# Hybrid attention and product-key layer on eight cores: norms by banks, tile one-hots on VectorE, four filler units at other places in the weight queue

## The chip, the cores and the metric

One Trainium2 chip; the program runs on all 8 of its cores, which don't talk to each other. The metric is the device time in microseconds of the slowest core, from launch to end. A core has TensorE (matrix products, PE in the profile), VectorE (DVE), ScalarE (ACT), GpSimd (POOL) and SyncE (SP), a software-managed SBUF, eight PSUM banks of 512 float32 values for each of 128 partitions, and 16 DMA engines.

## The reference

One layer over 512 latent tokens (an 8 x 64 grid) and 256 context tokens of width 2048, all float32. The parts that this case touches:

```python
mod = silu(c) @ w_ada + b_ada                  # 2048 x 12288; six sections
sh1, sc1, gt1, sh2, sc2, gt2 = split(mod, 6)
h = rms(x, g_pre_mix) * (1 + sc1) + sh1        # the same for the context tokens
qa, ka, va, cq, ckv, kpe, ga, gb = split(h @ w_in)
oa = neighbourhood attention(qa, ka, va)       # 16 heads x 64, window 8 x 16, and the context
ob = multi-head latent attention(cq, ckv, kpe) # 8 heads, rank 768 / 512, rotary keys
y = (sigmoid(ga) * (oa @ w_a) + sigmoid(gb) * (ob @ w_b)) @ w_out
x = x + gt1 * rms(y, g_post_mix)
h2 = rms(x, g_pre_ffn) * (1 + sc2) + sh2
# product keys: 8 heads, top 16 of 128 x 128 pairs of subkeys, so 128 experts a token
out = sum over the chosen experts e: gate_e * gelu(h2 . u[e]) * v[e]   # u, v: 16384 x 2048
x = x + gt2 * rms(out, g_post_ffn)
```

`rms(y, g)` is `y * rsqrt(mean(y * y) + 1e-6) * g` over the 2048 columns of a token.

## The kernel before

Each core computes 64 tokens (8 grid columns), and the keys and values it needs for them. A row of 2048 values of 64 tokens lies on 128 partitions in two banks: partition half h, bank j, 512 columns. So a sum over a row needs the two halves added, by a product with `halves` (`square_sum`).

**The weight queue.** SP loads all weights through one ring `w` of 16384 columns (8 MB), unit by unit in the order of the list `UNITS`. A unit is mostly 1 MB. SP waits with each unit until TensorE (`unit_done`) or VectorE (`a_used`) has used what lay in its place. `ka`, `va`, `cq`, `gate`, `qb`, `wo` and `wq` units are used by TensorE in the order of the list. `fill` units are sections 3 to 5 of `w_ada` and half of the last; VectorE adds each to a running sum (`acc`, line 677), in the order of the list too, before the step that `fill_before` names. They are spread through the list by `fillers(n)`; 56 of them go between `ckv` 6 and the end of the attention stage.

**Stages on TensorE.** `ada1` and `ckv` units; `kpe` (one unit, lines 1087 and 1088); eight `ka` blocks (line 1123) with the `qa` units (line 1035) between the last of them; eight `va` blocks (lines 1165 and 1168) with `cq`, `gate` and `qb` units between; neighbourhood attention with `gate` units; latent attention; `wa`, `wb`, `wo`; the norm in the middle; `wq`, the key scores, top-k on VectorE.

**The norm in the middle and at the end.** ScalarE squares both banks with a running sum (`row_sq`), TensorE adds the halves, ScalarE takes the root (its table of functions has to be loaded first), VectorE the reciprocal; then VectorE makes two passes over 1024 columns: bank times `rs` times `g1` (or `gate2`), and the sum with the residual. In the middle the second norm follows, with `scale2` and `shift2`. At the end one DMA stores both halves.

**The experts.** GpSimd gathers, for each of the 64 tokens of `t`, one row of `peer_u` per partition (1 MB a gather) into one of 14 slots; a slot is free when VectorE has done the dot product of its rows (line 988, two per `t`), for which TensorE spreads `h2` (line 1446). In the same loops every core works out which distinct experts its tokens chose and gives each a place in 64 tiles of 128: the side work. In it ScalarE reads tile and place of each expert (`read_places`, `ab`), GpSimd makes from them the one-hot of the place within the tile (`slot_q`, 128x128, line 359) and of the tile (`slot_a`, 128x64, line 360), ScalarE scales the second (lines 613 and 623), and TensorE adds up (`add_experts`, `add_weights`). VectorE's `value_rows`, after dot product 53, turns the sums into the list `v_idx`, which the 64 `peer_v` gathers wait for. TensorE multiplies each gathered tile with its weights (`add_rows`, line 1455); gathers of tiles without experts move nothing.

Of the kernel before, what the change touches and what calls it, by code (L numbers as in the profile page):

```python
# [73 lines left out]
UNITS += fillers(3) + [("ckv", 6)] + fillers(3) + [("ckv", 7)] + fillers(4) + [("kpe", 0)]  # L74
# [74 lines left out]
def build(nc, a):  # L149
# [70 lines left out]
    for i in range(SLOTS):  # L220
# [81 lines left out]
    with nc.Block() as block:  # L302

        @block.sync
        def _(sp):
# [12 lines left out]
            sp.wait_ge(out_ok, 1)  # L318
            sp.dma_start(a["out"], M.out[:, :, :]).then_inc(out_st, 16)
            sp.wait_ge(out_st, 16)  # L320

# [66 lines left out]
        def _(act):  # L388
# [72 lines left out]
            act.wait_ge(qz_zero, 1)  # L461
# [495 lines left out]

# [715 lines left out]
```

## Time and profile before

| | |
|---|---|
| median of 3 runs | 1120.54 us (1117.09 to 1209.88) |
| profiled execution | 1108.27 us |
| its span, slowest core (core 2) | 1106.4 us (the others 1098.9 to 1105.1) |
| busy: TensorE, VectorE, GpSimd, ScalarE | 83%, 40%, 22%, 18% |
| DMA | 358.45 MB, mean 324 GB/s |

The profile is one execution. The page has the shares above and the costliest groups of instructions; the trace behind it answers with windows (busy time of each engine in a stretch, the share of the 16 DMA engines that was busy and the GB/s), waits (who waited for whom), the timeline and the chain that ended last. The highest of the three times is one in which a part of the chip ran slower; it is not used.

### The profile page before, as it was taken

Reading aid. Unit: us, or ns where it says so; the run is one execution under the profiler, and the core shown is the slowest. Engines: PE = TensorE matmul, PEld = TensorE weight load, DVE = VectorE, ACT = ScalarE, POOL = GpSimd, SP = SyncE. Lnnn points to the kernel's source line nnn. Section 1 sums busy time; section 2 is a strip of 40 time slices with the busy share of each in tenths; the row PEclk is TensorE's granted clock in tenths of the full one; section 3 lists DMA queues with packets and bytes.
Section 4 is the critical chain, followed back from the end, with each engine's and each line's share of the span. In section 5 each row is a group of like instructions: output and inputs, shape, how many; then the busy total and the mean of one; then the engine's idle time right before and its main releaser. Section 6 shows DMA issues by size and latency. Waiting matters only on the chain.

```text
span 1106.4 us, 11581 instructions; the slowest of 8 cores (1098.9 to 1106.4 us)
## 1 busy us (share of the span) xinstructions
PE 914.4 (83%) x4398; PEld 452.0 (41%) x4398; DVE 446.5 (40%) x790; ACT 200.6 (18%) x645; POOL 243.1 (22%) x327
## 2 busy tenths in 40 slices
PE   0489999899899999999999765764578776899976
PEld 0134444454344444445575212213335654445432
DVE  3720067554233210222442001565998777900000
ACT  4211112110000000321111002021117876100000
POOL 2000000000000000000000000018968998445520
PEclk9879999999999999999999998985889999689999
DMA  8999999999998999899979999989999999999995
GB/s 264 347 337 339 337 335 339 338 333 334 345 328 287 336 307 319 270 345 342 325 255 342 344 341 335 341 287 324 339 345 324 339 341 334 307 329 340 342 326 214
DMA packets 55527, 358.45 MB, mean 324 GB/s; under 512 B 8920, under 2 KB 9960, under 8 KB 15336
## 3 DMA queue, kind: packets, MB, share of 16 engines
q1 hardware_dynamic: 34416, 236.49, 63.1%
q0 software_dynamic: 18464, 115.97, 31.0%
q10 hardware_dynamic: 2592, 5.25, 1.4%
q8 instruction: 35, 0.57, 0.2%
q14 instruction: 20, 0.16, 0.0%
HBM read 375.44 MB, written 0.52 MB: 340 GB/s over the span
## 4 chain that ended last, share of the span: by engine, by line
PE 47%; DMA 24%; POOL 12%; DVE 9%; issue 6%; ACT 1%; SPq 1%; POOLq 0%; ACTq 0%; DVEq 0%
PE ps L1035 10%; PE ps L1165 8%; POOL slot L331 7%; PE ps L1123 6%; DMA slot<-peer_v,v_idx 5%; PE ps L1076 5%; DMA w<-ka 5%; DVE slot L988 4%; DMA w<-wo 4%; POOL slot_q L359 3%; DMA x_rest<-x_restT 2%; POOL slot_a L360 2%; PE ps L1292 2%; PE ps L1322 2%; DMA w<-wq 2%
## 5 line engine op out<-in xcount | busy, mean ns | idle before, releaser
L331 POOL DMA_INDIRECT slot<-peer_u,idx x64 | 67.1, 1049 | 756.4 <-DVE idx L899 733.5
L677 DVE SCALAR_TENSOR_TENSOR acc<-w,c,acc 128x2048 f32<-128x2048 f32 x56 | 131.6, 2350 | 138.0 <-DMA w<-fill 136.8
L988 DVE SCALAR_TENSOR_TENSOR slot<-slot,ps 128x1024 f32<-128x1024 f32 x128 | 151.2, 1217 | 26.9 <-PE ps L1446 26.4
L1455 PE MATMUL ps<-slot,wz 128*64 128x512 f32 x512 | 116.5, 610 | 10.4 <-DMA slot<-peer_v,v_idx 9.7
L1446 PE MATMUL ps<-h_parts,halves_r 128*128 128x512 f32 x256 | 96.7, 491 | 21.5 <-DVE slot L988 17.4
L1123 PE MATMUL ps<-x_kv,w 128*128 128x448 f32 x256 | 99.6, 548 | 8.7 <-DMA w<-ka 8.7
L1455 PEld LDWEIGHTS ps<-slot,wz 128*64 128x64 f32 x512 | 57.6, 224 | 68.7 <-issue 46.4
L1165 PE MATMUL ps<-w,x_kv 128*128 128x512 f32 x192 | 84.4, 596 | 0.0
L1035 PE MATMUL ps<-w,h_own 128*64 128x512 f32 (+1 forms) x384 | 83.8, 579 | 0.0
L331 POOL DMA_INDIRECT slot<-peer_v,v_idx x64 | 63.7, 995 | 65.1 <-PE ps L1455 37.1
L1123 PEld LDWEIGHTS ps<-x_kv,w 128*128 128x128 f32 x256 | 48.7, 192 | 59.2 <-issue 46.5
L1446 PEld LDWEIGHTS ps<-h_parts,halves_r 128*128 128x128 f32 x256 | 47.7, 221 | 46.0 <-DVE slot L988 37.5
L1165 PEld LDWEIGHTS ps<-w,x_kv 128*128 128x128 f32 x192 | 35.8, 190 | 46.7 <-issue 45.9
L1015 DVE RECIPROCAL rs<-root 128x1 f32<-128x1 f32 x1 | 0.2, 165 | 131.4 <-ACT root L650 131.4
L1035 PE MATMUL ps<-w,yT 128*64 128x512 f32 x128 | 31.0, 604 | 18.5 <-DMA w<-wo 18.5
L1035 PEld LDWEIGHTS ps<-w,h_own 128*64 128x64 f32 x384 | 26.1, 137 | 49.1 <-issue 48.0
L1076 PE MATMUL ps<-w,x_kv 128*128 128x512 f32 x96 | 45.2, 607 | 0.9 <-DMA w<-ckv 0.9
L604 ACT ACTIVATE spare<-ps,minus 128x128 f32<-128x128 f32 x128 | 44.8, 362 | 1.9 <-PE ps L1492 1.8
L1048 PE MATMUL ps<-w,csilu 128*32 128x256 f32 x512 | 36.5, 436 | 8.9 <-DMA w<-ada 8.8
L359 POOL TENSOR_SCALAR slot_q<-place_c,ab 128x128 f32<-128x128 f32 x64 | 39.0, 610 | 1.3
L1500 PE MATMUL ps<-slot_a,slot_q 128*128 128x128 f32 x128 | 22.4, 298 | 18.0 <-ACT slot_a L613 17.7
L1035 PE MATMUL ps<-w,h2T 128*64 128x512 f32 x128 | 30.3, 621 | 4.6 <-DMA w<-wq 4.6
(294 smaller groups left out, 1069.2 us busy)
## 6 DMA issues: line engine op xcount, KB each, us to landing
w<-fill SPq DMA_DIRECT2D x56, 1024.0 KB, 14.3
w<-ada SPq DMA_DIRECT2D x32, 1024.0 KB, 21.0
w<-gate SPq DMA_DIRECT2D x32, 1024.0 KB, 11.7
w<-wo SPq DMA_DIRECT2D x16, 1024.0 KB, 22.5
w<-wq SPq DMA_DIRECT2D x16, 1024.0 KB, 21.5
w<-ka SPq DMA_DIRECT2D x8, 1024.0 KB, 15.1
w<-qa SPq DMA_DIRECT2D x8, 1024.0 KB, 15.1
w<-va SPq DMA_DIRECT2D x8, 1024.0 KB, 11.5
```

What stands on the lines that cost most here:

```text
L331: pool.indirect_dma_start(slot[n % SLOTS][:, :], None, a[src], bass.IndirectOffsetOnAxis(ap=rows, axis=0), bounds_check=last_row, oob_is_e ...
L359: pool.tensor_scalar(M.slot_q[:, i, :], M.place_c[:, 0:P], M.ab[:, t, 1:2], None, ALU.is_equal)
L604: last = act.activation(M.spare[:, i, :], ps[:, b % 2, P * i:P * i + P], ACT.Relu, bias=M.minus[:, 0:1], accum_out=M.ab[:, 2 * b + i // 2, ...
L677: dve.scalar_tensor_tensor(M.acc[:, section, :], M.w[:, PLACE[n]:PLACE[n] + SIZE["fill"]], M.c1[:, k:k + 1], M.acc[:, section, :], ALU.mul ...
L988: dve.scalar_tensor_tensor(rows, rows, 1.0, psf[:, 512 * b:512 * b + 1024], ALU.mult, ALU.mult, accum_out=M.dots[:, t, j:j + 1]).then_inc( ...
L1035: t = pe.matmul(ps[half(h), bank, 0:width], xT[:, k0 + k, :], w[:, k, h, :], start=first and k == 0, stop=last and k == n - 1)
L1048: t = pe.matmul(ps[32 * q:32 * q + 32, 7, 0:256], M.csilu[:, 2 * k:2 * k + 32], w[:, kk, 256 * q:256 * q + 256], start=(k == 0), stop=(k = ...
L1076: pe.matmul(ps[:, c, :], whole_chunk(c, k), w[:, i, :], start=(k == 0), stop=(k == KD - 1))
L1123: t = pe.matmul(ps[:, K_BANKS[b % 2], 0:NKV], w[:, k, :], M.x_kv[:, k, :], start=(k == 0), stop=(k == KD - 1))
L1165: pe.matmul(ps[:, 1 + c, :], M.x_kv[:, k, P * c:P * c + P], w[:, k - k0, :], start=(k == 0), stop=(k == KD - 1))
L1446: last = pe.matmul(ps[:, 4 + 2 * (n % BC_SLOTS) + h, :], M.halves_r[:, t:t + 1].to_broadcast([P, P]), M.h2_parts[:, 2 * j + h, :], start=T ...
L1455: last = pe.matmul(ps[half(h), j, :], M.wz[:, :, TILES[n]], slot[(OWN + n) % SLOTS][:, at:at + 512], start=(n == 0), stop=(n == OWN - 1))
```

## The change

Five edits.

- *Filler units.* One fewer ahead of `kpe`, one fewer ahead of each of `ka` 5, 6 and 7; one more ahead of `va` 1 and `va` 3, two ahead of `va` 7.
- *Norms.* ScalarE squares bank by bank, each as soon as its bank is complete; a root of `eps` ahead of it loads the table. VectorE multiplies each bank with `g1` (`gate2`) once ScalarE has read it, without waiting for the root, and takes the factor `rs` in the pass that adds the residual. `square_sum` adds two columns. In the second norm the product with `scale2` no longer waits for the root. The last pass and the store go in two halves.
- *Tile one-hots.* `slot_a` is made by VectorE at the end of its step t, for t = 20 to 51, instead of by GpSimd. TensorE now waits for GpSimd's `slot_oh` itself.
- *Semaphores.* The clearing of `qz` counts on `h_own_ok`, and `pv_ok` counts one more.
- The squares go into `h2` and `y`, which are free then, instead of `zn`.

```diff
-UNITS += fillers(3) + [("ckv", 6)] + fillers(3) + [("ckv", 7)] + fillers(4) + [("kpe", 0)]
+UNITS += fillers(3) + [("ckv", 6)] + fillers(3) + [("ckv", 7)] + fillers(3) + [("kpe", 0)]
...
-    UNITS += fillers(3) + [("ka", 5 + i), ("qa", 2 * i + 2), ("qa", 2 * i + 3)]
+    UNITS += fillers(2) + [("ka", 5 + i), ("qa", 2 * i + 2), ("qa", 2 * i + 3)]
 for i in range(4):
-    UNITS += fillers(2) + [("va", i), ("cq", 2 * i), ("cq", 2 * i + 1)]
+    UNITS += fillers(2 + i % 2) + [("va", i), ("cq", 2 * i), ("cq", 2 * i + 1)]
...
-UNITS += fillers(1) + [("va", 6), ("qb", 4), ("qb", 5), ("gate", 4), ("gate", 5)] + [("va", 7), ("gate", 6), ("gate", 7)]
+UNITS += fillers(1) + [("va", 6), ("qb", 4), ("qb", 5), ("gate", 4), ("gate", 5)] + fillers(2) + [("va", 7), ("gate", 6), ("gate", 7)]
```

```diff
 # SP
-            sp.wait_ge(out_ok, 1)
-            sp.dma_start(a["out"], M.out[:, :, :]).then_inc(out_st, 16)
-            sp.wait_ge(out_st, 16)
+            for j in range(2):
+                sp.wait_ge(out_ok, j + 1)
+                sp.dma_start(a["out"][:, j, :], M.out[:, j, :]).then_inc(out_st, 16)
+            sp.wait_ge(out_st, 32)
 # GpSimd, slot_one_hots
-                    pool.tensor_scalar(M.slot_q[:, i, :], M.place_c[:, 0:P], M.ab[:, t, 1:2], None, ALU.is_equal)
-                    last = pool.tensor_scalar(M.slot_a[:, i, 0, :], M.place_c[:, P:P + OWN], M.ab[:, t, 0:1], None, ALU.is_equal)
+                    last = pool.tensor_scalar(M.slot_q[:, i, :], M.place_c[:, 0:P], M.ab[:, t, 1:2], None, ALU.is_equal)
 # ScalarE, the end (the middle alike)
-            act.wait_ge(pv_ok, OWN)
-            act.activation(M.zn[:, :, :], ps[:, 0:2, :], ACT.Square, accum_out=M.ss[:, 3:4]).then_inc(row_sq, 1)
+            act.activation(M.root[:, 4:5], M.eps[:, 0:1], ACT.Sqrt)
+            for j in range(2):
+                act.wait_ge(pv_ok, OWN + j)
+                act.activation(M.h2[:, j, :], ps[:, j, :], ACT.Square, accum_out=M.ss[:, 3 + 2 * j:4 + 2 * j]).then_inc(row_sq, 1)
 # VectorE, the middle
+            dve.wait_ge(conv_ok, 3)
+            for j in range(2):
+                dve.wait_ge(row_sq, j + 1)
+                dve.tensor_tensor(M.zn[:, j, :], ps[:, 2 + j, :], M.g1[:, j, :], ALU.mult).then_inc(zn_ok, 1)
             dve.wait_ge(root_ok, 2)
             dve.reciprocal(M.rs[:, 1:2], M.root[:, 1:2]).then_inc(rs_ok, 1)
             dve.wait_ge(rs_ok, 2)
-            dve.wait_ge(conv_ok, 3)
-            dve.scalar_tensor_tensor(M.zn[:, :, :], ps[:, 2:4, :], M.rs[:, 1:2], M.g1[:, :, :], ALU.mult, ALU.mult).then_inc(zn_ok, 1)
-            dve.wait_ge(zn_ok, 1)
-            dve.tensor_tensor(M.x1[:, :, :], M.xo[:, :, :], M.zn[:, :, :], ALU.add).then_inc(x1_ok, 1)
+            dve.wait_ge(zn_ok, 2)
+            dve.scalar_tensor_tensor(M.x1[:, :, :], M.zn[:, :, :], M.rs[:, 1:2], M.xo[:, :, :], ALU.mult, ALU.add).then_inc(x1_ok, 1)
+            dve.wait_ge(x1_ok, 1)
+            dve.tensor_tensor(M.h2[:, :, :], M.x1[:, :, :], M.scale2[:, :, :], ALU.mult).then_inc(h2n_ok, 1)
...
 # VectorE, in the loop over t
+            def tile_one_hots(b):
+                dve.wait_ge(look_ok, b + 1)
+                if b >= TWO_RING:
+                    dve.wait_ge(w_mm, b - TWO_RING + 1)
+                for t in (2 * b, 2 * b + 1):
+                    last = dve.tensor_scalar(M.slot_a[:, t % (2 * TWO_RING), 0, :], M.place_c[:, P:P + OWN], M.ab[:, t, 0:1], None, ALU.is_equal)
+                last.then_inc(slot_oh_a, 1)
...
+                if 0 <= t - LOOK_AT - 2 < PAIR_LOOKUPS:
+                    tile_one_hots(t - LOOK_AT - 2)
 # VectorE, the end
+            dve.wait_ge(gate2_ok, 2)
+            for j in range(2):
+                dve.wait_ge(row_sq, 4 + j)
+                dve.tensor_tensor(M.zn[:, j, :], ps[:, j, :], M.gate2[:, j, :], ALU.mult).then_inc(f_n, 1)
             dve.wait_ge(root_ok, 4)
...
+            dve.wait_ge(f_n, 2)
+            for j in range(2):
+                dve.scalar_tensor_tensor(M.out[:, j, :], M.zn[:, j, :], M.rs[:, 3:4], M.x1[:, j, :], ALU.mult, ALU.add).then_inc(out_ok, 1)
 # TensorE
+            def square_sum(cols, bank):
+                for n, col in enumerate(cols):
+                    last = pe.matmul(ps[:, bank, 0:1], M.halves[:, :], M.ss[:, col:col + 1], start=n == 0, stop=n == len(cols) - 1)
+                last.then_inc(ssum_mm, 1)
...
-                last.then_inc(pv_ok, 1)
+                    if j or n == OWN - 1:
+                        last.then_inc(pv_ok, 1)
...
                 pe.wait_ge(slot_id, b + 1)
+                pe.wait_ge(slot_oh, b + 1)
```

## Rows read from the trace of the kernel before

**Rows 1.** Page of the profile: DMA share in 40 slices, in tenths.

```profile
DMA  8999999999998999899979999989999999999995
```

**Rows 2.** Windows, core 2: length; busy PE, PEld, DVE, ACT, POOL; clock, DMA share, GB/s.

```profile
164.00:300.00 136.00, 125.87 (x397) 59.76 (x398) 71.30 (x36) 14.67 (x30) 0.00 (x0) 0.99 0.99 338
300.00:450.00 150.00, 148.53 (x569) 65.52 (x567) 32.02 (x20) 10.40 (x22) 0.00 (x0) 1.00 0.92 307
450.00:603.00 153.00, 151.75 (x815) 85.21 (x816) 51.01 (x83) 27.29 (x55) 0.00 (x0) 1.00 0.94 320
603.00:720.00 117.00, 81.93 (x366) 26.29 (x364) 24.93 (x73) 8.69 (x19) 0.00 (x0) 0.96 1.00 340
840.00:940.00 100.00, 75.00 (x563) 57.93 (x562) 78.66 (x156) 73.81 (x359) 92.57 (x150) 1.00 0.99 334
940.00:970.00 30.00, 22.68 (x65) 13.56 (x65) 27.37 (x61) 5.23 (x19) 13.56 (x14) 0.72 0.92 311
```

**Rows 3.** TensorE's waits (total, times, longest), 164 to 316 us: core 2 twice, core 1.

```profile
PE ps L1123 <- DMA w<-ka: 8.7, 4, 3.2
PE ps L1087 <- DMA w<-kpe: 1.4, 1, 1.4
...
PE ps L1123 <- DMA w<-ka: 6.5, 4, 2.5
```

**Rows 4.** Page of the profile, groups of instructions: the fillers.

```profile
L677 DVE SCALAR_TENSOR_TENSOR acc<-w,c,acc 128x2048 f32<-128x2048 f32 x56 | 131.6, 2350 | 138.0 <-DMA w<-fill 136.8
```

**Rows 5.** Timeline of TensorE: start, us, instruction, idle time before it.

```profile
203.72 12.29 PE L1123 MATMUL ps<-x_kv,w 128*128 128x448 f32 x32 [3.24 <-DMA w<-ka]
...
296.28 13.99 PE L1123 MATMUL ps<-x_kv,w 128*128 128x448 f32 x32 [2.67 <-DMA w<-ka]
```

**Rows 6.** Chain that ended last: a va block and two cq units.

```profile
313.85 10.50 PE ps L1165 x24
...
326.23 2.58 PE ps L1035 x16
```

**Rows 7.** Timeline of GpSimd: a peer_u gather, the first peer_v gather.

```profile
926.57 1.07 POOL L331 DMA_INDIRECT slot<-peer_u,idx  x1 [0.16 <-issue]
...
943.39 1.07 POOL L331 DMA_INDIRECT slot<-peer_v,v_idx  x1 [5.07 <-DVE v_idx L968]
```

**Rows 8.** Instructions of four lines: nanoseconds min/median/max, first and last start.

```profile
L359 POOL TENSOR_SCALAR slot_q<-place_c,ab x64: 592/612/655, 834.9 to 937.3; 128x128 f32<-128x128 f32 x64
...
L360 POOL TENSOR_SCALAR slot_a<-place_c,ab x64: 432/437/482, 835.5 to 937.9; 128x64 f32<-128x64 f32 x64
...
L961 DVE TENSOR_SCALAR l_n<-ps x1: 217/217/217, 941.3 to 941.3; 128x64 f32<-128x64 f32 x1
...
L930 DVE TENSOR_SCALAR oh<-place_c,e x64: 267/358/742, 748.2 to 810.1; 128x128 bf16<-128x128 f32 x64
```

**Rows 9.** Timeline, all engines: the norm at the end.

```profile
1095.86 2.02 PE L1455 MATMUL ps<-slot,wz 128*64 128x512 f32 x8 [0.30 <-DMA slot<-peer_v,v_idx]
...
1097.93 1.02 ACT L648 ACTIVATE zn<-ps 128x1024 f32<-128x1024 f32 x1 [126.33 <-PE ps L1455]
...
1099.07 1.28 ACT L650 ACT_TABLE_LOAD   x1
...
1100.86 1.28 DVE L1018 SCALAR_TENSOR_TENSOR zn<-ps,rs,gate 128x1024 f32<-128x1024 f32 x1
1102.17 1.23 DVE L1020 TENSOR_TENSOR out<-x,zn 128x1024 f32<-128x1024 f32 x1
```

**Rows 10.** Timeline, ScalarE and VectorE: the second norm in the middle.

```profile
677.75 0.19 ACT L564 ACTIVATION_READ_ACCUMULATOR h<-x 128x1 f32 x1
...
679.10 1.28 DVE L836 SCALAR_TENSOR_TENSOR h<-x,rs,scale 128x1024 f32<-128x1024 f32 x1
```

**Rows 11.** Chain that ended last: the last weight unit of the queries.

```profile
699.15 20.27 DMA w<-wq
```

**Rows 12.** Waits: who for whom, us in total, times, the longest.

```profile
DVE topv L852 <- ACT sc L582: 28.7, 2, 21.3
```

More of the change, by code:

```diff
@@ L254, in build @@
          "ckvT_ready", "key_rope_swapped", "k_ready", "v_ready", "mod2_rows", "mod2_copied"))
-    (own_q, qa_t, qz_zero, qz_ok, cq_sq, ssum_mm, root_ok, rs_ok, cqn_ok, cq_t, cqT_ok, q_t, qnT_ok, qp_ok,
+    (own_q, qa_t, qz_ok, cq_sq, ssum_mm, root_ok, rs_ok, cqn_ok, cq_t, cqT_ok, q_t, qnT_ok, qp_ok,
      qp_t, qpT_ok, gate_ok, sig_ok) = (sem(n) for n in (
-         "own_queries_copied", "qa_transposed", "qz_cleared", "qz_ready", "cq_squares", "square_sums", "roots", "rs_ready", "cq_normed",
+         "own_queries_copied", "qa_transposed", "qz_ready", "cq_squares", "square_sums", "roots", "rs_ready", "cq_normed",
          "cq_transposed", "cqT_ready", "qn_transposed", "qnT_ready", "q_rope_steps",
@@ L460, in _ @@
             act.wait_ge(qa_t, 1)
-            act.wait_ge(qz_zero, 1)
+            act.wait_ge(h_own_ok, 2)
             for p in range(2):
@@ L557, in _ @@
                 last.then_inc(yT_ok, 1)
-            act.wait_ge(unit_done, done("wo", 15))
-            act.activation(M.zn[:, :, :], ps[:, 2:4, :], ACT.Square, accum_out=M.ss[:, 1:2]).then_inc(row_sq, 1)
+            act.activation(M.root[:, 5:6], M.eps[:, 0:1], ACT.Sqrt)
+            for j in range(2):
+                act.wait_ge(unit_done, done("wo", 8 * j + 7))
+                act.activation(M.h2[:, j, :], ps[:, 2 + j, :], ACT.Square, accum_out=M.ss[:, 1 + 3 * j:2 + 3 * j]).then_inc(row_sq, 1)
             act.wait_ge(ssum_mm, 2)
@@ L563, in _ @@
             act.wait_ge(x1_ok, 1)
-            act.activation(M.h2[:, :, :], M.x1[:, :, :], ACT.Square, accum_out=M.ss[:, 2:3]).then_inc(row_sq, 1)
+            act.activation(M.y[:, :, :], M.x1[:, :, :], ACT.Square, accum_out=M.ss[:, 2:3]).then_inc(row_sq, 1)
             act.wait_ge(ssum_mm, 3)
@@ L618, in slot_weights @@
                 act.wait_ge(wz_ok, b + 1)
-                act.wait_ge(slot_oh, b + 1)
+                act.wait_ge(slot_oh_a, b + 1)
                 if b >= 2:
@@ L835, in _ @@
             dve.wait_ge(rs_ok, 3)
-            dve.scalar_tensor_tensor(M.h2[:, :, :], M.x1[:, :, :], M.rs[:, 2:3], M.scale2[:, :, :], ALU.mult, ALU.mult).then_inc(h2n_ok, 1)
             dve.wait_ge(h2n_ok, 1)
-            dve.tensor_tensor(M.h2[:, :, :], M.h2[:, :, :], M.shift2[:, :, :], ALU.add).then_inc(h2_ok, 1)
+            dve.scalar_tensor_tensor(M.h2[:, :, :], M.h2[:, :, :], M.rs[:, 2:3], M.shift2[:, :, :], ALU.mult, ALU.add).then_inc(h2_ok, 1)
             step = [0]
@@ L1016, in _ @@
             dve.wait_ge(rs_ok, 4)
-            dve.wait_ge(gate2_ok, 2)
-            dve.scalar_tensor_tensor(M.zn[:, :, :], ps[:, 0:2, :], M.rs[:, 3:4], M.gate2[:, :, :], ALU.mult, ALU.mult).then_inc(f_n, 1)
-            dve.wait_ge(f_n, 1)
-            dve.tensor_tensor(M.out[:, :, :], M.x1[:, :, :], M.zn[:, :, :], ALU.add).then_inc(out_ok, 1)
+            dve.wait_ge(f_n, 2)
+            for j in range(2):
+                dve.scalar_tensor_tensor(M.out[:, j, :], M.zn[:, j, :], M.rs[:, 3:4], M.x1[:, j, :], ALU.mult, ALU.add).then_inc(out_ok, 1)
         @block.tensor
@@ L1151, in gate_unit @@
                 rows(GATE_BANKS[b], "gate", i, M.h_own, 2 * (i % 8), i % 8 == 0, i % 8 == 7)
-            def square_sum(col, bank):
-                pe.matmul(ps[:, bank, 0:1], M.halves[:, :], M.ss[:, col:col + 1], start=True, stop=True).then_inc(ssum_mm, 1)
+            def square_sum(cols, bank):
+                for n, col in enumerate(cols):
+                    last = pe.matmul(ps[:, bank, 0:1], M.halves[:, :], M.ss[:, col:col + 1], start=n == 0, stop=n == len(cols) - 1)
+                last.then_inc(ssum_mm, 1)
             def v_unit(n):
@@ L1208, in _ @@
             pe.wait_ge(cq_sq, 1)
-            square_sum(0, 5)
+            square_sum((0,), 5)
             for i in range(4):
@@ L1380, in _ @@
                 rows(3, "wo", 8 + i, M.yT, 2 * i, i == 0, i == 7)
-            pe.wait_ge(row_sq, 1)
-            square_sum(1, 0)
             pe.wait_ge(row_sq, 2)
-            square_sum(2, 1)
+            square_sum((1, 4), 0)
+            pe.wait_ge(row_sq, 3)
+            square_sum((2,), 1)
             pe.wait_ge(h2_ok, 1)
@@ L1506, in add_weights @@
                 pe.wait_ge(slot_w, b + 1)
+                pe.wait_ge(slot_oh, b + 1)
                 if b >= 4:
@@ L1546, in _ @@
                 add_rows(n)
-            pe.wait_ge(row_sq, 3)
-            square_sum(3, 2)
+            pe.wait_ge(row_sq, 5)
+            square_sum((3, 5), 2)
 def row_form(x):
```

10 lines of the change are left out of this document (5 added, 5 removed).

## The prediction

> **What bounds the kernel now.** I read the slices of the page first: the DMA digit is 9 nearly everywhere [rows 1]. All data come in at one rate. In the stretch that waits only for data, 603 to 720 us, the DMA engines are busy 1.00 of the time at 340 GB/s [rows 2], so a 1024 KB unit (1.049 MB) takes 1.049 / 340 = 3.08 us. The same stretch has TensorE idle for 35 of 117 us. A gain must therefore either fill a gap in the DMA or shorten what comes after the last byte.
>
> Then the windows by stage [rows 2], which show who is late where:
> - 164 to 300 us (key rope and the eight `ka` blocks): DMA 0.99, TensorE busy 125.9 of 136. TensorE waits for weights. The waits name them: 8.7 us for `ka` and 1.4 for `kpe`, 10.1 in all on core 2, the slowest; core 1 shows 6.5 for `ka` [rows 3].
> - 300 to 450 us (`va`, `cq`, `gate`, `qb`): TensorE busy 148.5 of 150, DMA 0.92. Now TensorE is the bound, the ring of 8 MB is full and the DMA idles 0.08 x 150 = 12.0 us.
> - 450 to 603 us (attention): TensorE 151.8 of 153, DMA 0.94, that is 9.2 us idle.
> - 603 us to the end: the DMA is the bound, with one gap where the `peer_u` gathers pass into the `peer_v` gathers (940 to 970 us, share 0.92, 2.4 us).
> - the tail: some 10 us from the last byte to the end, with nothing beside them (part 3).
>
> **1. The four fillers.** Each is 1 MB of `w_ada`, used by one VectorE instruction of 2.35 us [rows 4]. One leaves the queue ahead of `kpe`, and one each ahead of `ka` 5, 6 and 7. They return with `va` 1, `va` 3 and, two, ahead of `va` 7. Bytes are unchanged, and SP issues as many DMAs. What counts is who waits in each half.
>
> Early half, landing times less 3.08 us per filler moved so far. `kpe` landed at 176.0 and is wanted at 174.6: the wait of 1.4 goes. The `ka` block that TensorE started at 203.7 after 3.24 us of waiting [rows 5] now lands at 200.6, and TensorE, itself 1.4 earlier, wants it at 199.0: a wait of 1.6 stays. The last two blocks, 6 and 7 (7 started at 296.3 after a wait of 2.67 [rows 5]), land 9 and 12 us sooner, ahead of need. So 8.5 of the 10.1 us go. Block 7 also took 13.99 us against 12.29 for the block at 203.7; behind fewer waits I count those 1.7 as saved too. TensorE reaches `va` 0 some 10 us earlier, at 303.6 instead of 313.8.
>
> Late half. A `va` block takes 12.4 us (313.85 to 326.23) and its two `cq` units 2.6 [rows 6], so 15.0 us a step. The DMA brings 4.5 MB in a step with two fillers (13.9 us) and 5.5 MB with three (17.0 us). Adding up from `ka` 7 (it lands at 283.8), `va` 0 lands at 299.4 and is wanted at 303.6, `va` 1 at 316.4 for 318.6, `va` 3 at 347.3 for 348.9, `va` 5 at 382.9 for 383.7, `va` 7 at 418.5 for 421.7. All are in time, by 0.8 to 4 us. At 3.14 us per MB instead of 3.08 (the 307 GB/s at share 0.92 of rows 2 make 334) `va` 5 comes 1 us late. So the DMA goes nearly without a gap where it idled 12.0, and I take off 1 to 2 us. From 440 us TensorE's attention steps are unchanged and lie 8 to 9 us earlier; its weights are then 12 us ahead of need. Behind 603 the DMA goes on from an earlier point, provided that much idle time was left, and 12.0 + 9.2 covers it. The slowest core of the new kernel may be another, and core 1 has 2 us less of such waits. **I take 8 us**, with bounds 3 (margins of 1 us fail at each of four blocks) and 11. VectorE runs the moved fillers in order ahead of the reciprocal for `cq` and the rope of `q`. They land ahead of `va` 5 and `va` 7, which TensorE needs 12 us of work before it wants either result; if they came 10 us later they would cost what they exceed.
>
> **2. Tile one-hots to VectorE.** In 840 to 940 us a GpSimd step is the gather 1.07 and 0.16 of idle time ahead of it [rows 7], two 128x128 one-hots (0.61 each) and two 128x64 (0.44 each) [rows 8], 3.3 us. The DMA needs 1.049 / 334 = 3.14 us per gather [rows 2], so its backlog runs down, and the first `peer_v` gather, held until `v_idx` exists, starts at 943.39 [rows 7], when the last `peer_u` rows are nearly in. Without the two small ones the step is 3.31 - 0.87 = 2.44, under 3.14. VectorE is busy 78.7 of 100 us for 30 steps, 2.60 a step; two 128x64 comparisons at 0.22 (the nearest row [rows 8], which reads PSUM) add 0.44, so 3.0, still under 3.14. GpSimd's first one-hot, at 834.9 [rows 8], follows dot product 19; `v_idx` follows dot product 53. So `v_idx` comes near 835 + 34 x 3.0 + 1 = 938 us in old time, 5 us sooner, while the `peer_u` rows still land, and the gap of 2.4 us is gone. Since VectorE is then near 3.0 of 3.14 and other cores may have a smaller gap: **2 us**, bounds 0 to 3. Queued behind the new wait (for ScalarE's `ab`) are the next dot products; TensorE's spreads, ScalarE's gelu and the gathers wait for those. TensorE's added waits for the 128x128 one-hots find them done, two steps early.
>
> VectorE's own 128x128 one-hots, most of them beside GpSimd's, show what such a neighbour costs: 0.27 at the least, 0.36 in the median, 0.74 the longest [rows 8], so 0.09 more in the middle. The Trainium skill, SBUF — State Buffer, Who interferes with whom, says that a `tensor_scalar` in a 2-port mode and a GpSimd instruction hold the shared port pair one at a time, for the whole instruction. By that rule each one-hot could wait out a whole GpSimd instruction; the trace agrees in its longest and not in its median.
>
> **3. The norm at the end.** The last byte is in at 1095.86, 10.5 us before the end of the span. Now [rows 9]: last products 2.05, square 1.11 (to 1099.05), then sum, table load of 1.28, root and reciprocal to 1100.86, product 1.28, sum 1.23, and 3 us of store to the end at 1106.4. After:
> - Squares bank by bank: only the second 512 columns stand behind the last matmul. Half of the 1.02 is 0.5, with the accumulator read 0.7: gains 0.4.
> - Root table ahead: in the first norm the second root runs without a load although a Square stands between the two roots. From the end of that square to the pass behind the reciprocal it is 1.16 us (677.94 to 679.10 [rows 10]) against 1.81 here. Gains 0.65, less 0.2 for a second product with `halves`. The preload lies in ScalarE's idle time, 126 us here; if it did not, its 1.28 would only run beside the sum again, as now.
> - The product with `gate2` by banks runs beside sum and root (0.65 against 1.1), so behind the reciprocal stands one pass in two halves, 1.3 for 2.53: gains 1.2.
> - Two stores: the second is 256 KB, 0.75 us less data, but a second issue on SP and shorter runs: gains 0.4, bounds -0.3 to 0.8.
>
> Sum 2.45, **2.5 us**, bounds 1.5 to 4. The Trainium skill, ScalarE: Activation LUTs, What ACT_TABLE_LOAD costs, gives 1.28 us and a drain of 1.38 for a switch. The load's own row is 1.28 and the root begins at once behind it, so the trace shows no drain; by that page of the Trainium skill the tail would gain up to 1.4 more.
>
> **4. The norm in the middle.** The same edits save about 3.5 us of the 12.4 from 671.3 to 683.7: 0.4, 0.45, 1.25 of the two passes made one, and 1.3 because the product with `scale2` runs beside the square of `x1`. All of it is covered. At 671.3 eight `wq` units (24.7 us) are issued or in flight, and TensorE frees the first place at 685.6, 10 us before they are in; `wq` 15, issued at 699.15, lands 20.27 us later behind that backlog [rows 11], whether issued then or 3.5 us sooner. The first half's top-k starts earlier, but VectorE waits 28.7 - 21.3 = 7.4 us for the second half anyway [rows 12]. **0 us**; if the cover failed the 3.5 would be gain, so it is no loss from either side. Renamed semaphores cost nothing.
>
> **Sum.** 8 + 2 + 2.5 + 0 = 12.5 us. The profiled execution took 1108.27 us (span 1106.4), so 1095.8 for it. The three timed runs lie above it, median 1120.54, lowest 1117.09. I set the forecast against the median: **1108.0 us**, 1.1% less.
>
> **Rivals.**
> - *The late half goes short of data.* The margins of 0.8 to 4 us are less than the spread of landings, and TensorE then waits in `va` as it did in `ka`. For: a step with three fillers needs 17.0 us of DMA in 15.0 of work. Against: lighter steps between, gate units behind with slack. Gain 3 instead of 8: 1113. Chance 0.16.
> - *VectorE becomes the bound of the dot products* (slower than before). Where each tile one-hot waits out a 0.61 us GpSimd instruction the step is 2.60 + 2 x (0.22 + 0.61) = 4.26 us. Over 34 steps that is 34 x (4.26 - 3.31) = 32 us more before `v_idx`, and the gathers follow at that pace: 1120.5 - 10.5 + 32 = 1142. It eats the other gains from a step of 3.31 + 10.5 / 34 = 3.6 us on. Against: the 0.09 above, and a GpSimd that rests 0.7 us in each new step. Chance 0.06, half of it beyond 2% (1143). The port rule of the Trainium skill, taken for every instruction, is this case.
> - *Everything gives its upper bound:* 11 + 3 + 4, and the gaps left in attention close too: 1102 down to 1098. Chance 0.13, a small part of it beyond 2% (1098.1).
> - *The edits do not reach the path:* another core, with other gaps, sets the end, or the table is loaded again behind the Square. The tail's 1.2 to 2 us alone: 1118. Chance 0.07.
> - The forecast, 1104 to 1111: 0.58.
>
> The range 1096 to 1117 leaves out the slow rival, part of the last one, and the spread of the medians at either end. 2% (22 us) is about what a measurement of this kernel can tell from no change: faster 0.07, within 0.89, slower 0.04.
>
> **What would show it.** TensorE's waits for `ka` near 2 us, no slice below 0.9 between 350 and 450 us, `va` 0 starting near 304; no wait for `w<-va` over 2 us; gathers 3.1 us apart in 840 to 930, no gap ahead of the first `peer_v` rows; from the last byte to the end 8 us. It is wrong if TensorE waits for `va` or `gate`, if VectorE's step passes 3.3 us, or if the stretch from 603 to 720 gets shorter.

## The result and the profile after

The changed kernel took 1109.34 us (median of its six runs) and the kernel before, run beside it, 1119.66 us. The ratio, from which executions with a slower part of the chip are left out, is 0.992 [0.9903, 0.9938], that is 9.0 us less (6.9 to 10.9) by the ratio and 10.3 by the medians, where 12.5 was forecast; the forecast time was 1108.0. The profiled execution took 1109.53 us, its slowest core (core 3) 1107.7.

The DMA row of the page, in 40 slices of 27.7 us. Slices 13, 17 and 21, which had 8, 8 and 7 before [rows 1], have 9, 9 and 8:

```profile
DMA  9999999999999999999989999989999999999996
```

Windows of the kernel after, core 3, columns as in [rows 2]:

```profile
0.00:164.00 164.00, 115.79 (x720) 48.23 (x720) 60.65 (x97) 32.00 (x64) 8.21 (x7) 0.94 0.98 321
164.00:300.00 136.00, 132.15 (x415) 62.97 (x414) 62.90 (x34) 14.67 (x30) 0.00 (x0) 0.99 0.99 327
300.00:450.00 150.00, 145.26 (x560) 63.52 (x560) 41.54 (x26) 11.62 (x23) 0.00 (x0) 0.99 0.98 322
450.00:603.00 153.00, 151.75 (x818) 85.08 (x814) 50.78 (x84) 26.06 (x54) 0.00 (x0) 1.00 0.98 321
603.00:720.00 117.00, 80.75 (x360) 25.72 (x356) 24.44 (x74) 9.15 (x22) 0.00 (x0) 0.97 1.00 335
840.00:940.00 100.00, 87.06 (x597) 62.58 (x594) 96.64 (x241) 74.06 (x371) 73.17 (x96) 0.95 0.99 331
940.00:970.00 30.00, 24.55 (x82) 13.81 (x84) 16.53 (x36) 5.73 (x16) 10.71 (x12) 0.71 1.00 330
```

TensorE is busy 6 us more in 164 to 300 and 3 us less in 300 to 450. The DMA share in 300 to 450 went from 0.92 to 0.98 and in the attention (450 to 603) from 0.94 to 0.98, and the gap at 940 to 970 is closed. The last column holds a warning: in 603 to 720, where the DMA is busy 1.00, it moves 335 GB/s instead of 340. In 0 to 164 us, where the two kernels are the same code, the profile before reads:

```profile
0.00:164.00 164.00, 116.03 (x721) 48.33 (x721) 61.02 (x97) 32.00 (x64) 8.22 (x7) 0.94 0.98 327
```

Over the eight cores that is 327 to 329 GB/s before and 321 to 326 after. The two profiles come from executions in which data flowed at different rates, so their spans (1106.4 and 1107.7) can't be subtracted. The same change in an execution with the usual rate is `a1_again` below.

TensorE's waits for the two kinds of block, core 3 of after (before: 8.7 for `ka` [rows 3] and no row for `va`):

```profile
PE ps L1144 <- DMA w<-ka: 3.9, 2, 3.6
PE ps L1188 <- DMA w<-va: 3.3, 3, 2.1
```

The chain that ended last, after, in the `va` blocks, where before it stayed on TensorE [rows 6]:

```profile
307.91 14.81 DMA w<-va
322.76 10.57 PE ps L1188 x24
338.25 16.95 DMA w<-va
355.25 12.26 PE ps L1188 x24
373.25 19.16 DMA w<-va
392.46 10.57 PE ps L1188 x24
```

Three of its links are now DMAs: `va` 1, 3 and 5 are waited for, by 0.4, 2.1 and 0.8 us; 1 and 3 are the ones that got a third filler ahead. The block at 355.25 took 1.7 us more than its neighbours. Among the `ka` blocks of the same core one took 1.5 us more, behind the longest wait, and the last one, which took 13.99 us before [rows 5], did not:

```profile
203.20 13.78 PE L1144 MATMUL ps<-x_kv,w 128*128 128x448 f32 x32 [3.64 <-DMA w<-ka]
...
291.57 12.29 PE L1144 MATMUL ps<-x_kv,w 128*128 128x448 f32 x32
```

VectorE's lines in the dot products, 840 to 930 us; first after, then before:

```profile
L1004 DVE SCALAR_TENSOR_TENSOR slot<-slot,ps 128x1024 f32<-128x1024 f32 x64 | 75.4, 1214 | 1.8 <-PE ps L1469 1.7
L971 DVE TENSOR_SCALAR slot_a<-place_c,ab 128x64 f32<-128x64 f32 x60 | 12.3, 277 | 0.0
```

```profile
L988 DVE SCALAR_TENSOR_TENSOR slot<-slot,ps 128x1024 f32<-128x1024 f32 x57 | 67.4, 1219 | 12.2 <-PE ps L1446 12.1
...
L974 DVE TENSOR_TENSOR eact<-gelu,gateT 128x2 f32<-128x2 f32 x14 | 2.8, 197 | 5.6 <-ACT gelu L636 5.6
```

64 dot passes fit where 57 did, and VectorE's idle time in front of its dot passes and gates, 17.8 us, is down to about 2. Before, it waited for TensorE and ScalarE, while GpSimd was busy 92.6 of 100 us [rows 2]. Now it is itself the engine that sets the step, busy 96.6 of 100. The first `peer_v` gather, on GpSimd's timeline after:

```profile
932.05 1.07 POOL L332 DMA_INDIRECT slot<-peer_v,v_idx  x1 [8.55 <-DVE v_idx L984]
```

The norm at the end, all engines, after [rows 9]:

```profile
1099.86 2.02 PE L1478 MATMUL ps<-slot,wz 128*64 128x512 f32 x8 [0.46 <-DMA slot<-peer_v,v_idx]
...
1101.07 0.60 ACT L652 ACTIVATE h<-ps 128x512 f32<-128x512 f32 x1 [139.58 <-PE ps L1478]
...
1101.86 1.48 DVE L1035 TENSOR_TENSOR zn<-ps,gate 128x512 f32<-128x512 f32 x2 [144.31 <-ACT h L652]
1101.93 0.60 ACT L652 ACTIVATE h<-ps 128x512 f32<-128x512 f32 x1 [0.17 <-PE ps L1478]
1102.43 0.19 ACT L652 ACTIVATION_READ_ACCUMULATOR h<-ps 128x1 f32 x1
...
1102.67 0.61 PE L1177 MATMUL ps<-ss,halves 128*128 128x1 f32 x4 [0.79 <-ACT h L652]
1103.32 0.26 ACT L654 ACTIVATE root<-ps,eps 128x1 f32<-128x1 f32 x1 [0.70 <-PE ps L1177]
1103.61 0.16 DVE L1037 RECIPROCAL rs<-root 128x1 f32<-128x1 f32 x1 [0.27 <-ACT root L654]
1103.81 1.41 DVE L1041 SCALAR_TENSOR_TENSOR out<-zn,rs,x 128x512 f32<-128x512 f32 x2
1104.59 1.01 SPq L320 DMA_DIRECT2D out<-out  x2
```

No table load stands between square and root, one pass is left behind the reciprocal, and from the last byte (1099.86) to the end of the span are 7.8 us instead of 10.5.

### The profile page after: what moved, and what is told of

It is laid out like the page before. It is cut to its first block, busy times and chain, and to the rows that moved or that the text cites. A ratio compares the mean times of both kernels' runs of the same rounds, so it can differ in the third digit from the quotient of the medians.

```text
span 1107.7 us, 11662 instructions; the slowest of 8 cores (1093.6 to 1107.7 us)
## 1 busy us (share of the span) xinstructions
PE 923.7 (83%) x4402; PEld 450.7 (41%) x4402; DVE 452.8 (41%) x857; ACT 199.2 (18%) x651; POOL 215.8 (19%) x263
## 4 chain that ended last, share of the span: by engine, by line
PE 47%; DMA 33%; DVE 12%; issue 3%; POOL 2%; ACT 1%; SPq 1%; DVEq 0%; POOLq 0%; ACTq 0%
DMA slot<-peer_v,v_idx 10%; PE ps L1056 9%; DVE slot L1004 9%; PE ps L1144 8%; PE ps L1188 5%; PE ps L1097 5%; DMA w<-va 5%; DMA w<-wo 4%; DMA w<-ckv 3%; DMA w<-gt 2%; DMA x_rest<-x_restT 2%; PE ps L1315 2%; PE ps L1345 2%; DMA w<-wq 2%; DMA w<-ada 2%
## 5 line engine op out<-in xcount | busy, mean ns | idle before, releaser
L1478 PE MATMUL ps<-slot,wz 128*64 128x512 f32 x512 | 121.3, 622 | 21.2 <-DMA slot<-peer_v,v_idx 20.5
L1469 PE MATMUL ps<-h_parts,halves_r 128*128 128x512 f32 x256 | 101.9, 496 | 27.5 <-DVE slot L1004 23.0
L1188 PE MATMUL ps<-w,x_kv 128*128 128x512 f32 x192 | 86.1, 606 | 3.3 <-DMA w<-va 3.3
L1097 PE MATMUL ps<-w,x_kv 128*128 128x512 f32 x96 | 46.2, 619 | 1.3 <-DMA w<-ckv 1.2
L1069 PE MATMUL ps<-w,csilu 128*32 128x256 f32 x512 | 35.8, 428 | 11.4 <-DMA w<-ada 10.7
## 6 DMA issues: line engine op xcount, KB each, us to landing
w<-gate SPq DMA_DIRECT2D x32, 1024.0 KB, 13.8
```

Source lines behind the costliest of these rows:

```text
L1069: t = pe.matmul(ps[32 * q:32 * q + 32, 7, 0:256], M.csilu[:, 2 * k:2 * k + 32], w[:, kk, 256 * q:256 * q + 256], start=(k == 0), stop=(k = ...
L1097: pe.matmul(ps[:, c, :], whole_chunk(c, k), w[:, i, :], start=(k == 0), stop=(k == KD - 1))
L1188: pe.matmul(ps[:, 1 + c, :], M.x_kv[:, k, P * c:P * c + P], w[:, k - k0, :], start=(k == 0), stop=(k == KD - 1))
L1469: last = pe.matmul(ps[:, 4 + 2 * (n % BC_SLOTS) + h, :], M.halves_r[:, t:t + 1].to_broadcast([P, P]), M.h2_parts[:, 2 * j + h, :], start=T ...
L1478: last = pe.matmul(ps[half(h), j, :], M.wz[:, :, TILES[n]], slot[(OWN + n) % SLOTS][:, at:at + 512], start=(n == 0), stop=(n == OWN - 1))
```

## The experiments

The record names the chip of each: 13 for the `e` runs, 12 for the `a` runs and, some 20 minutes later, 12 again for `m1`, `m2`, `f1` and `t1`. The kernel before took 1108.39, 1107.74 and 1132.16 us beside the three groups; beside the last the granted clock was lower. Which chip the result and the first profile came from is not on record.

**One part alone.** `e1_fillers` has only the new order of the queue:

```
-... fillers(4) + [("kpe", 0)]          +... fillers(3) + [("kpe", 0)]
-    UNITS += fillers(3) + [("ka", 5 + i) ...   +    UNITS += fillers(2) + [("ka", 5 + i) ...
-    UNITS += fillers(2) + [("va", i) ...       +    UNITS += fillers(2 + i % 2) + [("va", i) ...
-... + [("va", 7) ...                   +... + fillers(2) + [("va", 7) ...
```

> The kernel before with the four moved filler units alone. Theory A (the terms of the prediction): 8 us faster, ratio 0.993; TensorE waits 0 to 2 us for va. Theory B (the late half goes short, seen in the profile after as waits for va): 2 to 4 us, ratio 0.997, with 5 us or more of TensorE's waits for va. Theory C (the gain is all in the fillers): 10 us, ratio 0.991.

Measured: 1099.78 us against 1108.39, ratio 0.9934 [0.992, 0.9949], 7.3 us less. On the slowest core TensorE's waits are 2.5 for `ka` and 2.1 for `va`, and `va` 0 starts at 303.4. The forecast of 8 us held within its size.

`e2_onehots` has only the tile one-hots on VectorE (`tile_one_hots` with its semaphore, the line gone from GpSimd's loop):

> The kernel before with the tile one-hots on VectorE alone (and the renamed counts of the cleared queries). Theory A: 2 us faster, ratio 0.998, the DMA without a gap ahead of the first peer_v rows. Theory B (the fillers gave less, the one-hots more, since v_idx comes 9 us or more earlier and every gather is issued sooner): 4 to 6 us, ratio 0.995. Rival of the prediction (VectorE becomes the bound): 5 us or more slower, a step of more than 3.3 us.

Measured: 1102.67 and 1106.24 us, too few for an interval; their mean is 3.9 us below 1108.39. Better evidence follows below, from single cores and from `a4_onehots_back`.

`e3_norms` has the two norms and the two stores:

> The kernel before with the edits of both norms and the two stores alone. Theory A: 2.5 us faster, ratio 0.998, and all of it behind the last peer_v rows: from the first pass over the last bank to the end 2.5 us less. Rival: the table is loaded again or the two stores cost a second fixed time, 0 to 1 us.

Measured: 1103.88 and 1104.39 us, again only two, 4.3 us below. In its trace the tail from the last matmul group to the end is 6.4 us, against 9.2 before.

`e4_middle` has the norm in the middle alone, the end as before:

```
-act.wait_ge(unit_done, done("wo", 15))   ... Square of zn by 1024 columns
+for j in range(2): act.wait_ge(unit_done, done("wo", 8 * j + 7)) ... Square by 512
```

> The kernel before with the edits of the norm in the middle alone. Theory A: no change, ratio 1.000 within 0.001, with 3 us or so less between the last wo unit and the first wq product and no less between that and the last wq landing. Rival (the norm is on the path): 3 us faster, ratio 0.997.

Measured: 1107.45 us, ratio 0.9997 [0.9986, 1.0007]. The part is 3.6 us shorter in its own stretch and worth nothing: from the end of the last `wo` product to the start of the first `wq` product the eight cores' median is 8.8 us in `e4` for 12.4 before, and in after it is 8.8 too (673.32 to 682.12 on core 3).

**The whole, and one part taken back.** `a1_again` is the changed kernel unaltered.

> The changed kernel once more, beside the next three. Theory A (the parts add up, and the slower data rate of the first measurement hid some): where a unit lands at the usual pace, 13 to 15 us faster than before, ratio 0.987, TensorE's waits for va 3 us or less. Theory B (the parts take the same gaps from each other): 9 us, ratio 0.992, whatever the rate.

Measured: 1095.14 us against 1107.74, ratio 0.9897 [0.9882, 0.9911], 11.4 us less (9.9 to 13.1). That is under the 13 to 15 us of theory A and over the 9 us of theory B. Its windows, core 5, show the usual rate in the same code as above:

```profile
0.00:164.00 164.00, 117.85 (x727) 49.53 (x728) 63.40 (x98) 31.99 (x64) 8.21 (x7) 0.95 0.99 329
164.00:300.00 136.00, 134.82 (x433) 63.85 (x432) 64.06 (x34) 15.27 (x32) 0.00 (x0) 1.00 1.00 339
300.00:450.00 150.00, 147.06 (x582) 64.70 (x583) 41.58 (x35) 14.85 (x32) 0.00 (x0) 1.00 0.99 330
```

and its waits of TensorE:

```profile
PE ps L1188 <- DMA w<-va: 1.5, 2, 1.1
...
PE ps L1144 <- DMA w<-ka: 1.2, 1, 1.2
```

Same kernel, data 2 to 4% faster in these windows: 2.7 us of waits instead of 7.2, each on the slowest core.

`a2_fillers_back` is the changed kernel with the old order of the queue:

> The changed kernel with the old order of the fillers: one-hots and norms alone. Theory A: 5 to 6 us faster than before, ratio 0.995 (tail 2.7 us by its rows, one-hots 2 to 3). Theory B: 5 us as well, but the changed kernel beside it then only 3 to 4 us faster than this one instead of 7 to 8.

Measured: 1102.1 us, ratio 0.996 [0.9945, 0.9976], 4.4 us less than before. The fillers are worth 11.4 - 4.4 = 7.0 us on top of the rest.

`a4_onehots_back` is the changed kernel with GpSimd making both one-hots again:

> The changed kernel with the tile one-hots back on GpSimd: fillers and norms alone. Theory A: 2 to 3 us slower than the changed kernel, with a gap of 2 us or so in the DMA ahead of the first peer_v rows and gathers 3.3 us apart. Rival (VectorE near its limit costs what the gap gives): no difference.

Measured: 1098.78 us, ratio 0.9915 [0.9897, 0.9933], 9.4 us less. The one-hots are worth 2.0 us, and what `a4` has over `e1`, 2.1 us, is the norms'. A difference of two ratios is uncertain by some 2 us. One check is left over: `a2`, with one-hots and norms, has 4.4 us where these sizes make 4.1. From the traces, medians of the eight cores of each profile, in us (a weighted row is a product of a gathered `peer_v` tile, line 1455 or 1478):

| | `va` 0 starts | first `peer_u` gather | from it to first weighted row | from it to last one | that one to the end |
|---|---|---|---|---|---|
| before | 310.4 | 738.6 | 229.0 | 355.2 | 9.2 |
| `e1_fillers` | 301.2 | 730.0 | 228.8 | 354.2 | 9.2 |
| `e2_onehots` | 310.8 | 739.0 | 216.8 | 353.2 | 9.2 |
| `e3_norms` | 311.3 | 738.9 | 228.4 | 354.3 | 6.4 |
| `a1_again` | 300.5 | 729.8 | 216.7 | 351.9 | 6.4 |
| `a2_fillers_back` | 309.9 | 737.2 | 216.1 | 352.1 | 6.4 |
| `a4_onehots_back` | 303.0 | 731.5 | 229.2 | 354.9 | 6.4 |
| after | 305.8 | 739.4 | 216.4 | 356.9 | 6.4 |

Each part moves its own column, and taken back it moves it back. The one-hots bring the first weighted row 12.2 us forward and the last one 2 to 3: the gathers between them are the DMA's. The row of after shows what the slower data did there: its first gather comes at 739.4, no earlier than before, where `a1_again` has 729.8.

The cores don't talk to each other, so each core of each execution is a measurement of its own, if its clock was the usual one. These are the spans of single cores with a mean granted clock of 0.935 or more, over all executions on record:

| | cores | median span | less than before |
|---|---|---|---|
| before, beside `e` | 105 | 1102.1 | |
| `e1_fillers` | 39 | 1094.1 | 8.0 |
| `e2_onehots` | 29 | 1099.7 | 2.4 |
| `e3_norms` | 30 | 1099.7 | 2.4 |
| `e4_middle` | 81 | 1101.8 | 0.3 |
| before, beside `a` | 60 | 1102.0 | |
| `a1_again` | 46 | 1088.8 | 13.3 |
| `a2_fillers_back` | 42 | 1097.2 | 4.9 |
| `a3_two_later` | 36 | 1089.0 | 13.0 |
| `a4_onehots_back` | 35 | 1091.8 | 10.2 |

A typical core gains 13.3 us and the slowest, which sets the time, 11.4; both ways of reading order the parts alike.

`a3_two_later` takes the extra fillers away from `va` 1 and `va` 3 and puts them ahead of the latent attention:

```
-    UNITS += fillers(2 + i % 2) + [("va", i), ...     +    UNITS += fillers(2) + [("va", i), ...
+ML_FILLERS = (3, 3, 2, 2, 1, FILL, 0)
```

> The changed kernel with the extra fillers of va 1 and va 3 moved on into latent attention (three instead of two in its first two steps), where the DMA idles too. If the late half is short of data (theory B of the fillers): TensorE's waits for va go, 2 to 4 us faster than the changed kernel. If the margins hold (theory A): the same time within 1 us, since the waits for va are only 2 us and the DMA must bring the same bytes.

Measured: 1095.39 us, ratio 0.9882 [0.9864, 0.9901], the same as `a1_again` within the intervals. TensorE waits for no `va` block on any core, where `a1_again` waits up to 2.5 us, but 2.7 us for `ka` on the slowest. At the usual rate the waits for `va` cost nothing that shows in the time.

**How thick the covers are.** `m1_middle_8` and `m2_middle_16` put 8 and 16 copies of 128x1024 on ScalarE into the middle norm, ahead of its first root:

```
+for i in range(8):   # 16 in m2
+    act.wait_ge(cq_sq, i + 1)
+    act.activation(M.y[:, :, :] ..., M.ident[:, :] ..., ACT.Copy).then_inc(cq_sq, 1)
 act.wait_ge(ssum_mm, 2)
```

> The changed kernel with the norm in the middle made longer on purpose: eight copies of 128x1024 on ScalarE (about 1.1 us each) between the square and the root, some 8.5 us. They compute nothing that is used. Theory A (the norm lies beside the wq transfers; TensorE, which needs 16 x 1.93 us of products and 3.5 us of transposes behind it, had 3.5 us to spare before and 7 after): 1 to 2 us slower than the changed kernel. Rival (the norm is on the path): 8.5 us slower.

> The same with sixteen copies, some 17.5 us. Theory A: the spare 7 us are used up and the rest shows: 10 us slower than the changed kernel. Rival (on the path): 17.5 us slower. If the cover is larger than counted: under 7 us slower.

Measured: 1126.14 and 1136.68 us; `t1_one_store` beside them, without copies, has 1126.72. In `m2` ScalarE's copies last 17.4 us, and the first product of the queries begins at 714.64:

```profile
690.02 17.36 ACT L565 ACTIVATE y<-ident 128x1024 f32<-128x1024 f32 x16
...
707.28 0.24 ACT L567 ACTIVATE root<-ps,eps 128x1 f32<-128x1 f32 x1
...
714.64 15.85 PE L1059 MATMUL ps<-w,h2T 128*64 128x512 f32 x60
...
718.12 11.69 SPq L317 DMA_DIRECT2D w<-wq  x7
```

The seven `wq` issues come only behind it, as TensorE frees their places. The totals compare badly, since the slowest core of `m1` is one of two at a granted clock of 0.87 in 164 to 300 us where its other six had 1.00, and `t1` had 0.81 to 0.87 on all eight. The stretch itself shows no such difference: from the products that turn the fillers' sum `acc` into rows (line 1365 of `t1`) to the first gather the eight cores' median is 152.6 us with 8 copies and 159.2 with 16, against 149.1 in `t1`. Counted from the last `wo` product it is 73.9 and 81.4 against 71.1. The norm itself became 7.8 and 16.5 us longer (16.6 and 25.3 for 8.8). So by these rows 7.8 us more cost about 3, where theory A had 1 to 2, and 16.5 us more cost 10, as it had; with the norm on the path they would have cost all of it. Six core spans of `m1` and three of `m2` had a granted clock of 0.935 or more; their medians, 1089.2 and 1094.2 us for 1088.8 of `a1_again`, put the costs lower still, at 0.4 and 5.4. Either way the 3.6 us that the edit saves lie inside the cover, which hides some 5 us or more beyond what the new norm takes.

`f1_seven_moved` moves three more fillers, from ahead of `ka` 2, 3 and 4 to `va` 0 and, two, `va` 4:

```
-    UNITS += fillers(3) + [("ka", i)]       +    UNITS += fillers(3 - (i > 1)) + [("ka", i)]
-    UNITS += fillers(2 + i % 2) + ...       +    UNITS += fillers(3 - (i == 2)) + ...
-UNITS += fillers(2) + [("va", 4), ...       +UNITS += fillers(4) + [("va", 4), ...
```

> The changed kernel with three more fillers moved: one fewer ahead of each of ka 2, 3 and 4, one more ahead of va 0 and two more ahead of va 4, one less ahead of none. Theory A (four moved units already close the gaps of the late half, and the early half has 1 to 3 us of waits left to give): no gain; TensorE's waits for va rise to 5 us or more, those for ka vanish, and the time is 1 to 4 us over that of the changed kernel, as the ring is full in the early half. Rival (each moved filler is worth its 3 us): 3 to 6 us faster than the changed kernel.

Measured: 1157.51 us, some 30 above its neighbours and outside every expectation. All six executions took 1156 us or more; of eleven of the kernel before beside them three took over 1150. Windows of `f1`, core 3, then of `t1`, core 5:

```profile
164.00:300.00 136.00, 131.97 (x364) 61.87 (x364) 54.69 (x29) 14.11 (x29) 0.00 (x0) 0.86 0.83 273
300.00:450.00 150.00, 143.00 (x460) 60.82 (x459) 44.18 (x20) 7.36 (x17) 0.00 (x0) 0.87 0.93 308
450.00:603.00 153.00, 152.22 (x574) 71.20 (x574) 35.53 (x72) 24.48 (x53) 0.00 (x0) 0.80 0.81 267
```

```profile
164.00:300.00 136.00, 136.00 (x359) 62.83 (x358) 59.61 (x32) 14.11 (x29) 0.00 (x0) 0.81 0.90 283
300.00:450.00 150.00, 146.25 (x536) 64.23 (x535) 42.91 (x25) 7.96 (x18) 0.00 (x0) 0.99 0.97 321
450.00:603.00 153.00, 152.22 (x775) 82.24 (x774) 47.26 (x78) 27.08 (x57) 0.00 (x0) 0.99 0.95 314
```

In 450 to 603 us TensorE is equally busy in both, at a granted clock of 0.80 and 0.99 (0.80 to 0.86 over the eight cores of `f1`, 0.99 to 1.00 over those of `t1`), and gets 574 matmuls done instead of 775. The time is lost there: by the medians of the cores `va` 0 starts at 326.8 in `f1` and 327.6 in `t1`, and the first gather at 795.6 and 759.3. Its waits for `va` are 5.5 us and for `ka` 3.7, too little for that. Four core spans of `f1` had a granted clock of 0.935 or more; their median, 1094.8 us, is 6 over that of `a1_again` (1088.8) and on theory A's side, so the rival, a gain by each further filler, is refuted as far as four spans can. Whether the order of the queue brought the clock down, or it fell there for another reason, stays open: the record has no run that changes only one of the two.

`t1_one_store` makes the last pass and the store in one piece each:

```
-for j in range(2): dve.scalar_tensor_tensor(M.out[:, j, :] ...   sp: two stores
+dve.scalar_tensor_tensor(M.out[:, :, :] ...                      sp: one store
```

> The changed kernel with the last pass and the store whole again (one pass of 128x1024, one store of 512 KB). Read by the rows behind the last tile's landing, which took 10.5 us before and 7.8 us after: Theory A: 8.2 to 8.3 us. Rival (the two stores give nothing): 7.8 us.

Measured once: 1126.72 us, with no partner to compare. Its tail, by the traces of the eight cores, is 6.8 us against 6.4 with two halves of pass and store: 0.4 us, as theory A had it.

## Why the forecast came out, and which terms missed

**The time and the gain.** The time, 1108.0 for 1109.34, came closer than the gain, 12.5 for 9.0 (6.9 to 10.9). Part of that is luck: the sum was made against a profiled execution of 1108.27 and carried over to a median of 1120.54, as if the two differed by spread alone. Made for the usual rate of data, it held there: 11.4 us (9.9 to 13.1) beside a kernel before of 1107.74.

**The rate of the data.** The prediction set the difference between 1108.27 and 1120.54 aside. The rates in code that both kernels share, 321 to 326 GB/s in after for 327 to 329 before, say that the result ran on slower data, and every landing of step 1 moves with them. That the slower data took the gain from 11.4 to 9.0 is argued, not shown: no part was run alone beside the result, no profile of the kernel before exists at that rate, and the two intervals touch (9.9 to 13.1 and 6.9 to 10.9).

**Step 1, the fillers (8 us).** At the usual rate 7.0 to 7.3, and 8.0 on a typical core. There the early half went as forecast: on the slowest cores TensorE's waits for `ka` were 1.2 to 2.5 us where 2 was forecast, and `va` 0 began at 299.8 to 303.4 where 303.6 was. In the result the step failed by its own sign of being wrong, "if TensorE waits for `va`": it waited 3.3 us, once 2.1, where "none over 2" was said, and 3.9 for `ka`. The term that was mis-sized is the 1 to 2 us taken off for all margins together. Two things are missing in it. The first is the rate: `va` 0 began at 307.4, 7.5 us later than in `a1_again`, and 3.3 of these were there when `kpe` began (174.84 and 171.53), in the same code. The second is what follows a wait. The prediction counted the 1.7 us of one long block as saved with the waits; behind the waits of 3.64 and 2.11 us two such blocks came back, 1.5 and 1.7 us longer, at a granted clock of 0.89 and 0.86 for 1.00 in their neighbours. Waits and long blocks of the slowest core are 10.1 + 1.7 us before, 7.2 + 3.2 in after and 2.7 + 0 in `a1_again`.

The rival of a late half short of data came true in its sign. Its price is not shown: at the usual rate `a3_two_later` takes the waits for `va` away and gains nothing.

**Step 2, the one-hots (2 us).** 2.0 us by difference, 2.4 to 3.0 on a typical core. But its road was another. VectorE's step was forecast at 3.0 and GpSimd's gathers 3.1 apart: they are 2.90 apart (one stands at 876.78, the eighth after it at 899.95, 23.17 / 8) against 3.31 before, and the first `peer_v` gather stands at 932.05 where 938 was forecast, with the first `peer_u` gather at 743.7 for 742.4 before. The term that was too high is what the two one-hots add to VectorE's step, 0.44 us. Busy time per step went from 2.60 to 96.64 x 2.90 / 100 = 2.80, so 0.20. Two rows of after show a part of it:

```profile
882.06 0.41 DVE L971 TENSOR_SCALAR slot_a<-place_c,ab 128x64 f32<-128x64 f32 x2
882.39 1.21 DVE L1004 SCALAR_TENSOR_TENSOR slot<-slot,ps 128x1024 f32<-128x1024 f32 x1
```

The next pass starts before the pair's 0.41 us are over, so the pair costs 0.33 there; in the step after it, where small sums stand beside the pair, it is not hidden. The small sums and products, one of each in two steps, fell from 0.29 and 0.20 us to 0.17 and 0.16. The extra 6 us bring nothing, as the DMA is busy 0.99 to 1.00 on either side. For the same reason the forecast gain, the gap of 2.4 us, was right.

**The rival of a VectorE that becomes the bound.** It did become the engine that sets the step, 96.6 of 100 us busy, and the step of 2.90 us still lay below the 3.14 us that the DMA needs; the margin was 0.24 us. Its one-hots beside GpSimd's, after, nanoseconds as in [rows 8]:

```profile
L971 DVE TENSOR_SCALAR slot_a<-place_c,ab x64: 240/249/369, 836.2 to 924.3; 128x64 f32<-128x64 f32 x64
```

```profile
L360 POOL TENSOR_SCALAR slot_q<-place_c,ab x64: 601/616/632, 835.5 to 922.9; 128x128 f32<-128x128 f32 x64
```

A median of 249 ns stands 9 above the least and the longest is 369, beside neighbours of 616 that take 4 ns more than before (612 [rows 8]). GpSimd is busy 73 of the 100 us, so the two often run at once. The Trainium skill, SBUF — State Buffer, Who interferes with whom, has the two engines hold the shared ports one at a time, for a whole instruction, where VectorE's is in a 2-port mode. By that rule some of the 64 would show up to 0.6 us more, and the trace has at most 0.13; whether these instructions ran in such a mode no row tells.

**Step 3, the norm at the end (2.5 us).** 2.8 by the traces (9.2 to 6.4), about 2.1 by the ratios. From the end of the squares to the pass behind the reciprocal are 1.2 us (1102.62 to 1103.81) where 1.16 and 0.2 for a second product made 1.36; the two halves of pass and store bring 0.4, as forecast; the last byte to the end is 7.8 for 8. The surplus of 0.3 is inside the bounds. The Trainium skill, ScalarE: Activation LUTs, What ACT_TABLE_LOAD costs, adds a drain of 1.38 us to the load. The trace shows no gain of that kind: the stretch from the square to the pass fell by 0.6 us, from 1.81 to 1.19, where the rows without a drain had given 0.65 less 0.2.

**Step 4, the norm in the middle (0 us).** Right by direct test: 3.6 us shorter, ratio 0.9997. The bound "if the cover failed" was 3.5; `m1` and `m2` put the edge of the cover some 5 us or more beyond the new length: by the traces 16.5 us more cost 10, and 7.8 us more about 3.

## What to carry to other kernels

Read the rate of the data and the granted clock in a stretch that the change doesn't touch before comparing two profiles: if the rate differs, so do all margins that are worked out per megabyte. When transfers are moved from where an engine waits to where it has slack, work out the landing of each block at the slowest rate that the runs show, not only at that of the one trace. Two waits of 2 us can cost more than 4, as the block behind a wait may run at a lower clock. And a short instruction that is moved to a busy engine need not lengthen its step by its own duration: here two of 0.25 us made it about 0.2 longer.

## What the runs showed of the hardware

- The same kernel before took 1108.39 us on chip 13, 1107.74 on chip 12, 1132.16 on chip 12 some 20 minutes later, and 1119.66 beside the result. So the chip alone doesn't explain it. In the profiles of the first two groups a core moves 326 to 330 GB/s in the first 164 us, and in after 321 to 326. The last group had the full rate, but on some or all cores a granted clock of 0.81 to 0.88 in 164 to 300 us, where the first two have 0.96 to 1.00. Seven core spans of the kernel before there had a mean clock of 0.935 or more, and their median, 1102.3 us, is that of the other groups.
- The granted clock fell in single blocks too. A `ka` block takes 12.29 us and a `va` block 10.57; over the eight cores of after five `ka` blocks took 13.8 to 14.0 and three `va` blocks 12.26. Each of the eight stands behind one of TensorE's longer waits, 1.95 to 3.64 us, but not every such wait is followed by one: at 203.72 before, a block behind 3.24 us took 12.29 [rows 5].
- In the profiled execution of `f1_seven_moved` all eight cores ran the attention at a granted clock of 0.80 to 0.86, and it took 1162.57 us. The cause stays open.
